# Order of the per-head value products, and five instead of six expert groups computed ahead

### What does this kernel compute?

```python
# attention, per head:  (NSA: three branches with gates; neighbourhood: 512 + 256 context keys)
p = masked_softmax(s, kpos[None, :] <= tpos[:, None])
return jnp.einsum('bhqs,bshd->bqhd', p.astype(v.dtype), v)
...
# peer_ffn
q = (xb @ wq).reshape(PEER_BLOCK, PEER_HEADS, 2, PEER_HALF)
s = jnp.einsum('thpd,hpkd->thpk', q, sub_keys).astype(jnp.float32)
s_top, i_top = lax.top_k(s, PEER_TOPK)
cand_s = (s_top[:, :, 0, :, None] + s_top[:, :, 1, None, :]).reshape(PEER_BLOCK, PEER_HEADS, PEER_TOPK * PEER_TOPK)
...
best_s, best_pos = lax.top_k(cand_s, PEER_TOPK)
experts = jnp.take_along_axis(cand_i, best_pos, axis=-1)
g = jax.nn.softmax(best_s, axis=-1)
act = jax.nn.gelu(jnp.einsum('thkd,td->thk', expert_u[experts], xb).astype(jnp.float32))
wgt = (g * act).astype(xb.dtype)
return jnp.einsum('thk,thkd->td', wgt, expert_v[experts])
```

### What was edited?

Two things are changed. In the three attentions the value products of a step were issued by key tile, the two heads in turn within a tile, after the waits for both heads; now all tiles of head 0 are issued after head 0's wait, and then all of head 1. And AHEAD is 5 instead of 6, with the groups read back beside the whole groups 0, 2, 4, 6 and 8 instead of 0, 2, 3, 5, 6 and 8: combine has 24 units in place of 32, scatter 16 as before, and experts 11 whole groups and 5 others (216 units) in place of 10 and 6 (208).

```diff
--- before.py
+++ after.py
@@ -41,9 +41,9 @@
 TD = T - P
 G_BATCH = TD // G_TOK
 PEER_GROUPS = 16
-AHEAD = 6
-
-FILLS = {n: a for a, n in enumerate((0, 2, 3, 5, 6, 8))}
+AHEAD = 5
+
+FILLS = {2 * a: a for a in range(AHEAD)}
 SCALE = 0.125
 NEG = -1e30
 EPS = 1e-6
@@ -870,19 +870,17 @@
                         rope_tensor(p + 1, raw[:, :], lin[UQ[p + 1] % 2][:, :])
                 if g >= 3:
                     for hh in range(2):
+                        rows = head_rows(hh)
+                        out = o_banks[p2 % 2][rows, i2 * P:(i2 + 1) * P]
                         te.wait_ge(*act.at("nsa moved", hh, g - 3))
-                    if b2 == 0 and i2 == 0 and p2 >= 2:
-                        te.wait_ge(*dve.at("nsa out", p2 - 2))
-                    for j in range(1 if b2 == 0 else i2 + 1):
-                        for hh in range(2):
-                            rows = head_rows(hh)
-                            out = o_banks[p2 % 2][rows, i2 * P:(i2 + 1) * P]
-                            if b2 == 0:
-                                t = te.matmul(out, vc[0:N_CMP, rows], PT[hh][0][0:N_CMP, 0, :], start=True, stop=False)
-                            else:
+                        if b2 == 0:
+                            if i2 == 0 and p2 >= 2:
+                                te.wait_ge(*dve.at("nsa out", p2 - 2))
+                            t = te.matmul(out, vc[0:N_CMP, rows], PT[hh][0][0:N_CMP, 0, :], start=True, stop=False)
+                        else:
+                            for j in range(i2 + 1):
                                 t = te.matmul(out, vals[b2 - 1][:, j, rows], PT[hh][b2][:, j, :], start=False, stop=(b2 == 2 and j == i2))
-                            if b2 == 0 or j == i2:
-                                t.then_inc(*pe.next("nsa sums", hh, g - 3))
+                        t.then_inc(*pe.next("nsa sums", hh, g - 3))
 
         def scalar():
             after(sc, "nsa projections")
@@ -1341,18 +1339,16 @@
                             t = te.transpose(t_bank[hh][:, j * P:(j + 1) * P], was[:, j * P:(j + 1) * P], ident[:, :])
                         t.then_inc(*pe.next("fx turned", hh, m - 1))
                 run(more, 2)
-                if m:
-                    for hh in range(2):
+                for hh in range(2):
+                    rows = head_rows(hh)
+                    if m:
                         te.wait_ge(*act.at("fx moved", hh, m - 1))
-                    if i2 == 0 and p2 >= 2:
-                        te.wait_ge(*dve.at("fx out", p2 - 2))
-                    for j in range(i2 + 1):
-                        for hh in range(2):
-                            rows = head_rows(hh)
+                        if i2 == 0 and p2 >= 2:
+                            te.wait_ge(*dve.at("fx out", p2 - 2))
+                        for j in range(i2 + 1):
                             t = te.matmul(o_banks[p2 % 2][rows, i2 * P:(i2 + 1) * P], v[p2 % 2][:, j, rows], PT[hh][(m - 1) % 2][:, j, :],
                                           start=(j == 0), stop=(j == i2))
-                            if j == i2:
-                                t.then_inc(*pe.next("fx sums", hh, m - 1))
+                        t.then_inc(*pe.next("fx sums", hh, m - 1))
                 run(more, 3 if i < TT - 1 else 1 << 30)
 
         def scalar():
@@ -1574,15 +1570,13 @@
                         t.then_inc(*pe.next("na turned", hh, m - 1))
                     run(more, 4)
                     for hh in range(2):
+                        rows = head_rows(hh)
                         te.wait_ge(*act.at("na moved", hh, m - 1))
-                    if i2 == 0 and p2:
-                        te.wait_ge(*dve.at("na out", p2 - 1))
-                    for j in range(NKT):
-                        for hh in range(2):
-                            rows = head_rows(hh)
+                        if i2 == 0 and p2:
+                            te.wait_ge(*dve.at("na out", p2 - 1))
+                        for j in range(NKT):
                             t = te.matmul(o_bank[rows, i2 * P:(i2 + 1) * P], v[p2 % 2][:, j, rows], PT[hh][:, j, :], start=(j == 0), stop=(j == NKT - 1))
-                            if j == NKT - 1:
-                                t.then_inc(*pe.next("na sums", hh, m - 1))
+                        t.then_inc(*pe.next("na sums", hh, m - 1))
                 run(more, 4 if i < TT - 1 else 1 << 30)
 
         def scalar():
@@ -1941,7 +1935,7 @@
         ended("keys")
 
     def combine(before, st, vals, index, work, stage, gT, iT, jT, less_g, less_i, own_h, own_g, own_e, first_rows):
-        U = take(32)
+        U = take(24)
         slot16 = sb(st, "slot16", [P, 2 * K16])
         cand = sb(st, "cand", [P, H8, N_CAND])
         oh = [sb(st, f"oh{half}", [P, H8, K16, K16]) for half in range(2)]
@@ -1976,7 +1970,7 @@
                     for k in range(KT):
                         m = te.transpose(o_banks[k // 4][:, k % 4 * P:(k % 4 + 1) * P], whole_h[:, k, :], ident[:, :])
                     m.then_inc(*pe.next("whole h"))
-                if n == 27:
+                if n == 20:
                     turn_res(1)
             turn_res(2)
             turn_res(3)
@@ -1996,14 +1990,14 @@
                 sc.wait_ge(*dve.at("less best", i))
                 sc.activation(res[i % 2][:, 0, :], res[i % 2][:, 0, :], ACT.Exp).then_inc(*act.next("slot exp", i))
 
-            run(more, 14)
+            run(more, 10)
             sc.wait_ge(*pe.at("whole h"))
             for half in range(2):
                 sc.activation(own_h[:, half * KT // 2:(half + 1) * KT // 2, :], o_banks[half][:, :].rearrange("p (k c) -> p k c", c=P), ACT.Copy).then_inc(*act.next("own h"))
             exp(0)
-            run(more, 16)
+            run(more, 12)
             exp(1)
-            run(more, 16)
+            run(more, 12)
             exp(2)
             run(more)
             take_res(1)
@@ -2091,10 +2085,10 @@
             for i in range(TT):
                 if i == 2:
                     first_rows()
-                for n in range(8):
-                    split_lo_pool(U[8 * i + n] + 1)
-                    if n >= 6:
-                        heads = slice(0, 4) if n == 6 else slice(4, H8)
+                for n in range(6):
+                    split_lo_pool(U[6 * i + n] + 1)
+                    if n >= 4:
+                        heads = slice(0, 4) if n == 4 else slice(4, H8)
                         o = oh[1][:, heads, :, :]
                         gp.wait_ge(*dve.at("places", 1, i))
                         gp.tensor_tensor(o, o, idxf[:, heads, 1, :].unsqueeze(2).to_broadcast([P, 4, K16, K16]), ALU.mult).then_inc(*pool.next("picked", i))
@@ -2135,7 +2129,7 @@
         def scalar():
             after(sc, before)
             sc.dma_start(iota[:, :], tabs("iota", P)).then_inc(*iota_in.next("in"))
-            more = ahead_scalar(U, stage, 32)
+            more = ahead_scalar(U, stage, 24)
             sc.wait_ge(*iota_in.at("in"))
 
             def last_one(s):
@@ -2436,7 +2430,7 @@
             fetch_weights(whole[0][1][:5])
             after(sy, before)
             for b in range(2):
-                sy.wait_ge(*u_out[b].at(KT * AHEAD - 2 + b))
+                sy.wait_ge(*u_out[b].at(38 + b))
                 sy.wait_ge(*g_out[b].at(G_BATCH - 2 + b))
             fetch_g(AHEAD, 0, None)
             fetch_g(AHEAD, 1, None)
```

### What did one profiled run look like?

One profiled execution on the slowest core, in us unless ns is written; L12 is line 12 of the kernel. 1 busy time (PEld: TensorE's weight loads), 2 busy tenths in 40 slices (PEclk: granted clock), 3 DMA queues, 4 the chain that ended last, 5 costly groups with the idle time before them and its releaser, 6 DMA issues. The chain is left out here.

```text
span 3393.4 us, 45295 instructions
## 1 busy us (share of the span) xinstructions
PE 3174.8 (94%) x17180; PEld 2691.2 (79%) x17180; DVE 2244.5 (66%) x4382; ACT 1304.5 (38%) x2292; POOL 831.2 (24%) x768
## 2 busy tenths in 40 slices
PE   7899989999999999997988989888989999999998
PEld 6455558888777788885766877888989999999998
DVE  4775546455566574645553337998878888888886
ACT  3344433223333332333452223336953333334333
POOL 1000430000100110013000013478843433433431
PEclk9789989999999999997999999999999999999999
DMA  3332112322211222221111222354589999899893
GB/s 140 140 130 83 44 44 93 106 88 91 84 57 56 75 96 97 94 99 54 59 41 56 99 81 82 106 190 169 224 305 322 324 323 324 315 324 337 314 321 125
DMA packets 182695, 518.34 MB, mean 153 GB/s; under 512 B 15184, under 2 KB 77648, under 8 KB 177360
## 3 DMA queue, kind: packets, MB, share of 16 engines
q1 hardware_dynamic: 129344, 307.27, 26.1%
q0 software_dynamic: 40464, 160.45, 13.4%
q10 hardware_dynamic: 12672, 47.73, 3.7%
HBM read 478.69 MB, written 36.70 MB: 152 GB/s over the span
## 5 line engine op out<-in xcount | busy, mean ns | idle before, releaser
L234 PE MATMUL bank<-h_hi,w_hi 128*128 128x512 f32 (+1 forms) x2528 | 965.2, 382 | 68.1 <-DVE h_lo L300 13.1
L234 PE MATMUL bank<-h_lo,w_hi 128*128 128x512 f32 (+1 forms) x2528 | 949.8, 376 | 0.0
L208 DVE TENSOR_TENSOR w_lo<-w_raw,w_hi 128x1024 fp32r<-128x1024 f32 (+1 forms) x460 | 589.6, 1282 | 304.2 <-ACT w_hi L202 300.8
L202 ACT ACTIVATE w_hi<-w_raw 128x1024 fp32r<-128x1024 f32 (+1 forms) x508 | 546.3, 1075 | 531.9 <-PE bank L234 513.9
L234 PEld LDWEIGHTS bank<-h_hi,w_hi 128*128 128x128 f32 x2528 | 484.6, 192 | 154.8 <-issue 49.7
L234 PE MATMUL bank<-h_hi,w_lo 128*128 128x512 f32 (+1 forms) x2528 | 596.1, 373 | 9.5 <-POOL w_lo L215 9.4
L234 PEld LDWEIGHTS bank<-h_lo,w_hi 128*128 128x128 f32 x2528 | 485.6, 192 | 66.0 <-issue 10.3
L234 PEld LDWEIGHTS bank<-h_hi,w_lo 128*128 128x128 f32 x2528 | 459.9, 189 | 75.6 <-POOL w_lo L215 10.4
L234 PE MATMUL bank<-e_hi,w_hi 128*128 128x384 f32 x1024 | 345.2, 337 | 9.2 <-DVE e_lo L2316 9.2
L234 PE MATMUL bank<-e_lo,w_hi 128*128 128x384 f32 x1024 | 344.1, 336 | 0.0
L2225 POOL DMA_INDIRECT own_row<-in_u_rows,own_e x128 | 156.7, 1224 | 298.0 <-DVE sums L2353 261.3
(11 more groups left out here) (419 smaller groups left out, 4622.2 us busy)
## 6 DMA issues: line engine op xcount, KB each, us to landing
w_raw<-in_w SPq DMA_DIRECT2D x476, 512.0 KB, 3.9
ada_w<-in_ada_w POOLq DMA_DIRECT2D x24, 1024.0 KB, 5.1
expert_weights<-G ACTq DMA_DIRECT2D x12, 2048.0 KB, 7.3
Gin<-expert_weights SPq DMA_DIRECT2D x32, 768.0 KB, 9.8
w_raw<-in_w SPq DMA_DIRECT2D x32, 704.0 KB, 4.0
hidden_ahead<-u_stage ACTq DMA_DIRECT2D x48, 192.0 KB, 2.9
ahead<-hidden_ahead SPq DMA_DIRECT2D x24, 384.0 KB, 6.7
na_bias<-in_bias ACTq DMA_DIRECT2D x4, 896.0 KB, 4.5
```

The costliest lines, as they stand in the source:

```text
L202: sc.activation(w_hi[s][:, 0:n], w_raw[raw_slot[u]][:, 0:n], ACT.Copy).then_inc(*w_hi_made.next(u))
L208: ve.tensor_tensor(w_lo[s][:, 0:n], w_raw[raw_slot[u]][:, 0:n], w_hi[s][:, 0:n], ALU.subtract).then_inc(*w_lo_made.next(u))
L234: m = te.matmul(out, wt, moving, start=(not low and k == 0 and moving is hi), stop=(low and k == len(blocks) - 1))
```

### How long did it take before?

| | us |
|---|---|
| median of 3 runs | 3389.81 |
| lowest, highest | 3389.73, 3394.82 |
| profiled execution, its own time | 3394.82 |
| its span in the trace | 3393.4 |

### What did the forecast say?

The prediction took TensorE as the limit in the three attentions and experts, VectorE as the fuller engine in combine. 3389.8 + 31 (order) + 19 (moved units) = 3440 us, 8 in 10 between 3408 and 3456.

### What happened to the run time?

Slower: a run takes 0.88% more time than it did.

| | before | after |
|---|---|---|
| median, us | 3391.12 (4 runs) | 3420.42 (4 runs) |
| lowest to highest | 3389.73 to 3394.82 | 3416.38 to 3424.34 |
| span of the profiled execution | 3393.4 | 3420.4 |

The change made the kernel slower: ratio 1.0088, 95% interval 1.0076 to 1.0099, which is 29.3 us between the medians. In the experiments the kernel before ran eight times again, median 3392.45 us; one of the eight took 6783.28 us and is left out of the ratios.

The account below looks back on a forecast made before the run.

Parts of the forecast that it names:

- Eight units more in experts: Expert stage: TensorE busy end to end, 0.174 us a record, so eight units of 24 matmuls cost 33.4 us.
- Combine gives back little: Combine: VectorE is fuller, 38.6 of 40 us against TensorE's 30.9, so removing eight units gives back only 14 us.
- Order of the products: Three attentions: one head alone falls back to 110 ns a record; 39 us lost, 31 us after gaps and earlier start.
- that step of the prediction: Attention value products: only the seam between heads still overlaps, so n key tiles lose n-1 times 0.22 us.
- the earlier start of head 0: Attentions: head 0 can start before head 1's copy; with gaps this takes the 39 us loss to 31 us.
- The other term: Eight hidden units moved from combine to experts: 33.4 us cost less 14 us given back, about 19 us.
- the two durations of VectorE's operation: Combine: one operation takes 4.45 us once and 2.29 us once, as VectorE loses time beside GpSimd's splits.

### Why was the prediction right in direction and too large?

The main cause of the 29 us is the move of eight hidden units (24 matmuls each) to the expert stage, where TensorE has no room. There they cost 33.2 us (890.3 to 923.5 us); combine, the stage from which they were taken and in which VectorE picks the best candidates, got only 15.8 us shorter (159.6 to 143.8 us). With five groups ahead alone the kernel took 3412.6 us against 3392.5. The second cause is the order of the value products, all of head 0 and then all of head 1 in place of the heads in turn: alone it gave 3406.3 us.

**Eight units more in experts: 33.4 us forecast, 33.2 measured.** The prediction priced them by the stage's time per record, 0.174 us, as TensorE is busy there from end to end. The step held: with five groups ahead alone the stage grew by 31.4 us (890.3 to 921.7), and with four by 35.6 more.

**Combine gives back little: 14 us forecast, 15.8 measured.** The step held. VectorE's busy time there fell from 146.1 to 137.5 us, and its time without work from 13.5 to 6.3 us, of which 7.3 us before had been waits for ScalarE and GpSimd; after the change it waited for no other engine in this stage. TensorE, with 106.9 of 143.8 us busy, did the waiting instead:

```profile
PE bank L1961 <- DVE pres L2023: 12.7, 1, 12.7
...
PE bank L234 <- ACT w_hi L202: 11.5, 2, 7.9
POOL oh L2094 <- DVE oh L2068: 10.6, 2, 5.9
...
PE bank L234 <- POOL w_lo L215: 9.6, 2, 9.3
```

The first line is a direct wait for VectorE. The two for w_hi and w_lo are waits for splits of weights; GpSimd, which makes w_lo, stood 10.6 us itself in front of an operation that needed VectorE's result. What was left is VectorE's own chain. With four groups ahead (16 units in combine) the stage was still 134.1 us, although TensorE was busy for 77.1 us only. What still shortens it is that VectorE's same 355 instructions take less time: 146.1, 137.5 and 127.8 us with 32, 24 and 16 units, for each of which GpSimd makes one w_lo. The last 10 us that combine gave back (144.1 to 134.1) are this alone, for VectorE's busy time fell by 10.0 us (137.8 to 127.8). That the splits cause the whole of it is argued; one operation shows it directly: it (the product of oh and less_last) took 2.29 us when it started with GpSimd idle and 4.32 us when a GpSimd operation was under way. The Trainium skill, "SBUF — State Buffer", section "SBUF: two separate sides", calls the pair of ports that the two engines share an exclusive lock: the one that starts first holds it for the whole instruction. With that rule the trace agrees: 4.32 us is the operation's 2.29 and most of the GpSimd operation ahead of it.

**Order of the products: 31 us forecast, 14 measured alone (10 by the start of combine).** This term failed, in its size. The mechanism held: with both heads in the same half of the array, still in alternation, a step of 12 products took 2.83 us in place of 1.53. The Trainium skill, "TensorEngine Tiling (Array Packing)", section Key Properties, says that different tiles can execute LdWeights and Matmul in parallel; by that the trace agrees, 55 ns a record in alternation and 111 ns in one half.

Two things made the term too large. First, I let the heads overlap for one pair of products where the first head ends and the second begins. They overlap for more, nearly two: a step of six tiles would have taken 2.60 us by that step of the prediction and took 2.46. A step with two key tiles took 0.66 us in either order, and changing the head every two tiles cost 0.05 us a step. So steps lose 0, 0.27, 0.49 and 0.93 us for 2, 3, 4 and 6 tiles, not 0.22, 0.44, 0.66 and 1.10. Over all steps that is 16 x 0.93 + 8 x 0.76 + 8 x 0.76 = 27 us, not 39 (0.76 is the loss of a set of steps with one to four tiles; the steps of the NSA stage take the same times as those of the forgetting stage).

Second, about half of the 27 us or more did not reach the end. The neighbourhood stage shows where much of it went. The first fence has the kernel before, four steps' products of 24 records each: the first two steps have units of the next pair to run between them, the last two, at the start of the last pair, have none. The second fence has the same steps after:

```profile
1699.17 1.53 PE L1583 MATMUL bank<-na_pt,na_v 128*64 128x128 f32 x24
...
1710.37 1.53 PE L1583 MATMUL bank<-na_pt,na_v 128*64 128x128 f32 x24
...
1747.07 1.53 PE L1583 MATMUL bank<-na_pt,na_v 128*64 128x128 f32 x24 [1.12 <-ACT na_pt L1610]
...
1753.58 1.53 PE L1583 MATMUL bank<-na_pt,na_v 128*64 128x128 f32 x24 [1.16 <-ACT na_pt L1610]
```

```profile
1705.18 2.46 PE L1578 MATMUL bank<-na_pt,na_v 128*64 128x128 f32 x24
...
1717.29 2.45 PE L1578 MATMUL bank<-na_pt,na_v 128*64 128x128 f32 x24
...
1755.06 2.45 PE L1578 MATMUL bank<-na_pt,na_v 128*64 128x128 f32 x24 [0.31 <-ACT na_pt L1604]
...
1761.64 2.46 PE L1578 MATMUL bank<-na_pt,na_v 128*64 128x128 f32 x24 [0.31 <-ACT na_pt L1604]
```

Where TensorE has units of the next pair to run and does not wait for the copy, the distance between steps grows by the whole loss, from 11.20 to 12.11 us. In the last pair, which has no units beside it, TensorE waited 1.16 us for ScalarE's copy of the probabilities (na_pt), and the wait fell to 0.31 us: the products of head 0 now start before head 1's copy is there, and the distance goes only from 6.51 to 6.58 us. The whole stretch of neighbourhood products went from 149.0 to 154.9 us, 5.9 us for steps that lost 14.9. TensorE's waits for these copies fell from 9.5 to 3.0 us over the stage, which is 6.5 of the 9.0 us that did not show; the rest was not followed. The kernel with both heads in one half, which still waits for both copies before its first product, bears this out: its steps lost 16 x 1.30 = 20.8 us, the waits for the copies stayed at 9.6 us, and the stretch grew by 16.0 us. The prediction had named the earlier start of head 0 and taken off a fifth for it and for gaps; in this stage it took three fifths.

In the forgetting stage the waits for the copies fell from 3.3 to 1.0 us. Its stretch of copies and products took 212.8 and 212.9 us in the two traces with the heads one after the other, and 209.2 to 209.7 us in the four other traces of experiments, in which the heads take turns in this stage after every tile or every two. So some 3.3 of its 6.1 us arrived. (The kernel before had 211.6 us, at a granted clock of 0.94 between 1100 and 1180 us, where the six others had 0.98 to 1.00; that belongs to neither order.) In the NSA stage the waits fell from 2.4 to 0.2 us, and the distance of two three-tile steps that lose 0.27 us each went from 3.46 to 3.49 us. How much of that stage's loss was hidden in all is not shown, as its length differed by 5 us between traces of one order.

**The sum.** 31 + 19 = 50 us forecast, 29 measured. The order's term was 17 us too large (31 against 14 alone). Of the 14, some 4 may be no doing of the order: the stretch of scatter was 4.7 us longer in the trace of the order alone, most of it in one late transfer from DRAM, and it was not longer with both parts changed. The other term, 33.4 - 14 us, came out as 20.1 us with five groups ahead alone and as 33.2 - 15.8 = 17.4 us in the stages of the changed kernel. The two parts measured alone add up to 33.9 us, not 29.3, within their intervals of 5 to 6 us.

### What carries over to other kernels?

Work computed ahead pays for itself in full only in a stage where its engine is not the one that ends last: price it by the records of the stage that receives it, and price what is given back by the idle time and waits of the stage that loses it. Products of 64 rows of output should alternate between the halves of the array, after every product or every two, which cost the same here within 0.05 us a step. Such a gain is worth its full price only in steps where no other engine's result arrives last; look at that wait step by step before multiplying.

### What was not expected of the hardware?

Before the runs I had read the two durations of VectorE's operation as a slowdown; in fact the two engines took turns. Timeline of VectorE in the kernel after, the operation with two large inputs, and then of GpSimd around its two executions:

```profile
2199.47 2.29 DVE L2075 TENSOR_TENSOR oh<-oh,less_last 128x2048 f32<-128x2048 f32 x1
...
2305.63 4.32 DVE L2075 TENSOR_TENSOR oh<-oh,less_last 128x2048 f32<-128x2048 f32 x1
```

```profile
2200.81 3.20 POOL L215 TENSOR_TENSOR w_lo<-w_raw,w_hi 128x1024 fp32r<-128x1024 f32 x1 [1.51 <-ACT w_hi L202]
```

```profile
2305.41 2.39 POOL L215 TENSOR_TENSOR w_lo<-w_raw,w_hi 128x1024 fp32r<-128x1024 f32 x1
2307.76 4.39 POOL L2094 TENSOR_TENSOR oh<-oh,idxf 128x1024 f32<-128x1024 f32 x1
```

At 2305.63 us VectorE's operation met one of GpSimd's that ran until 2305.41 + 2.39 = 2307.80; 2307.80 + 2.29 = 2310.09, and it ended at 2309.95. GpSimd's next one, issued at 2307.76, took 4.39 us, as if it had stood still until VectorE's end (2309.95 us). At 2199.47 us GpSimd was idle, and VectorE took 2.29 us; GpSimd's operation issued at 2200.81 took 3.20. So an operation can cost its own time and the rest of the other engine's. The 4.45 and 2.29 us of the kernel before, on which the prediction rested, fit this too: the longer one started at 2265.91 us, while GpSimd's splits ran until 2261.65 + 6.57 = 2268.22 us, and 2268.22 + 2.29 = 2270.51, where it ended at 2270.36:

```profile
2261.65 6.57 POOL L215 TENSOR_TENSOR w_lo<-w_raw,w_hi 128x1024 fp32r<-128x1024 f32 x2 [0.34 <-ACT w_hi L202]
```

TensorE overlaps two products of one half with two of the other even when they are issued in pairs: 8 records in 0.66 us in both orders, 24 records in 1.58 us in runs of two and 1.53 in alternation, but 2.46 us in runs of six and 2.83 us when both heads use one half.
